# Capping the weight stream at three transfers in flight ahead of the up product of an encoder layer

## The chip, the cores and the metric

The kernel runs as one program on all 8 cores of one Trainium2 chip. The cores don't talk to each other: each computes 64 of the 512 positions of the sequence and loads its own copy of all that it needs. The metric is the device time of the slowest core in microseconds (us), as a median over runs. The trace is that of one profiled execution; where no core is named, it is core 2, the one with the longest span.

## The reference

One layer of a bidirectional encoder on x of 512 positions by 1024 columns, all in float32. Three token mixers run side by side, are gated and summed, and a gated MLP follows:

```
h = rmsnorm(x)
aq, ak, av, dq, dk, dv, dz, db, da, mq, gates = split(h @ w_in)
y_attn = windowed attention(aq, ak, av)          # |i - j| <= 128, relative bias, sink
y_dn   = gated DeltaNet, forward + backward      # chunks of 64, a chain over the chunks
y_mem  = cross attention(mq, rmsnorm(mem) @ w_kv)
merged = sum_b sigmoid(gate_b) * (y_b @ w_br_b)
x = x + merged @ w_out
h = rmsnorm(x)
a, b = split(dwconv3(h @ w_up) + bias)
x = x + (silu(a) * b) @ w_down                   # inner width 2816
```

## The kernel before

**The order of work.** `walk_order` writes one list of steps, `ORDER`, and every engine walks it. Its early part computes the keys and values of the DeltaNet for all positions (products `dn`), then the core's own columns (`zq`, `akv`, `am`, `mkv`). Its middle part interleaves the chunked DeltaNet (steps `decs`, `dec`, `levw`, `levy`, `uw`, `mn`, then `chain`), which are many small 64x64 matmuls on TensorE, with attention steps and with pieces of the products `gate` and `by`. Then come the branch product `bd`, the output product `wout`, the wide product `up` (five blocks of eight units), its narrow rest `ul`, and `down` (22 units).

**The weight stream.** All weights of the large products lie in HBM as 144 units of 128 partitions by 1024 float32 columns, 512 KB each, in the order of use. Units 0 to 77 belong to what stands ahead of the up product, units 78 to 117 to `up`, 118 to 121 to `ul` and 122 to 143 to `down`. SyncE (SP) issues every one of them with one DMA on its own queue, in `load_unit` (line 856), and each has the whole of 16 DMA engines. TensorE's products of the later part read the float32 units in place (lines 960 to 981); those of the early part go through splits into high and low parts by ScalarE and VectorE (lines 1528 and 1833).

**The ring.** A unit lands in a slot of a ring. The ring begins with 6 slots and is widened four times, when other tiles are dead: by 3 slots (`raw_hi`, unit 39), 7 (`raw_more`, unit 56), 3 (`raw_chain`, unit 72) and 7 (`raw_late`, unit 75), so it has 26 in the end. `RAW_PLACE[u]` gives a unit's slot, the unit that was there before, and how many units the slot has had; each slot has a semaphore `raw_loaded[slot]` that rises by 16 with every landing. Ahead of a unit SP waits until the unit before it in the slot has been used (`UNIT_DONE`), or, for the first unit of an added area, until that area is free (line 855). Nothing else holds it: when seven slots come free together, seven DMAs are issued one behind the other.

**SP's walk.** SP issues the first six units and the inputs, then walks `ORDER`. At the end of each unit's use it issues as many units as the ring then has room for. Between them, at the steps named in its loop, it issues the other transfers: the bias rows out to HBM and back as a band (lines 884 and 890), and the residual and the gain of the second norm, `xo` and `g_ffn` (lines 896 and 897), at the step `oT`. They stand in the same queue as the units. The result goes out at the end.

**TensorE** waits for a unit's semaphore ahead of its first use of that unit. Its program has 5912 weight loads and as many matmuls.

Of the kernel before, what the change touches and what calls it, by code (L numbers as in the profile page):

```python
# [70 lines left out]
RAW_N, HI_N = 6, 3  # L71
RAW_MORE = (3, 7, 3, 7)
# [343 lines left out]
G_FIRST, D_FIRST, U_OF, NTH, UNITS, LAST_USE, UNIT_DONE = {}, {}, {}, {}, [], [], []  # L416
# [35 lines left out]
def units_before(step):  # L452
    return sum(ends_unit(o) for o in ORDER[:ORDER.index(step)])


def ring_places(n, *more, units=range(len(UNITS))):

    queue, out, places_ = [(i, None, 0) for i in range(n)], {}, n
    for u in units:
        for since, added in more:  # L460
            if u == since:
                queue = [(places_ + i, None, 0) for i in range(added)] + queue
                places_ += added
        slot, before, nth = queue.pop(0)
        out[u] = (slot, before, nth + 1)
        queue.append((slot, u, nth + 1))
    return out
# [4 lines left out]
AREAS_FREE = (pieces("mkv", 1)[-1], max((("attn_o", 1), ("mout",)), key=ORDER.index), ("chain", OTHERS - 1), ("uw", 0))  # L472
RAW_SINCE = [units_before(st) + RAW_N + sum(RAW_MORE[:n]) for n, st in enumerate(AREAS_FREE)]
RAW_PLACE = ring_places(RAW_N, *zip(RAW_SINCE, RAW_MORE))
SPLIT_UNITS = [u for u in range(len(UNITS)) if u not in WHOLE]
HI_PLACE = ring_places(HI_N, units=SPLIT_UNITS)


SPLIT_NTH = {u: n + 1 for n, u in enumerate(SPLIT_UNITS)}

# [13 lines left out]
def encoder_layer(nc, W, out, stop=None):  # L494
# [7 lines left out]
    with ctx:  # L502
# [14 lines left out]
        def signal(name):  # L517
            return ctx.enter_context(nc.semaphore(name))
# [166 lines left out]
        raw_loaded = [signal(f"raw_loaded{i}") for i in range(RAW_N + sum(RAW_MORE))]  # L685
# [50 lines left out]
        def d_freed(f):  # L736

            return d_free[f % D_N], D_FREED_AT[f]
# [45 lines left out]
        def in_ring(place_, *areas):  # L784
            for area in areas:
                if place_ < area.shape[1]:
                    return area[:, place_, :]
                place_ -= area.shape[1]

        def raw_of(u):  # L790
            return in_ring(RAW_PLACE[u][0], raw, raw_hi, raw_more, raw_chain, raw_late)

        def lo_of(u):
            return w_lo[:, RAW_PLACE[u][0], :]

# [3 lines left out]
        def area_fills(n):  # L799

            return ([], [D_FIRST[("attn_o", 1)], D_FIRST[("mout",)]], [D_FIRST[("chain", OTHERS - 1)] + d for d in range(2)], [D_FIRST[("uw", 0)] + d for d in range(3)])[n]

        def wait_for_unit(engine, u):

            slot, _, nth = RAW_PLACE[u]
            engine.wait_ge(raw_loaded[slot], 16 * nth)
# [33 lines left out]
        def _(sync):  # L840
            ident = CONST_COLS["after"][0]

            def load_unit(u):
                slot, before, _ = RAW_PLACE[u]
                if before is not None:

                    name, value = UNIT_DONE[before]
                    sync.wait_ge(SIG[name], value)
                elif u in RAW_SINCE:

                    if RAW_SINCE.index(u) == 0:
                        sync.wait_ge(g_full, G_FIRST[("mkv", 1)] + MT)
                    else:
                        for f in area_fills(RAW_SINCE.index(u)):
                            sync.wait_ge(*d_freed(f))
                sync.dma_start(raw_of(u), W["stream"][u]).then_inc(raw_loaded[slot], 16)

            done = min(RAW_N, n_units)
            load_unit(0)
            for t in range(X_LOADS):  # L860
                n = min(X_LOAD, X_COLS - X_LOAD * t)
                sync.dma_start(xt[:, X_LOAD * t:X_LOAD * t + n], W["xs"][t, :, 0:n]).then_inc(x_in[t], 16)
            sync.dma_start(w_ba[:], W["w_ba"]).then_inc(ba_in, 16)
            for u in (1, 2):
                load_unit(u)
            sync.dma_start(cst[:, 0:ident], W["consts"][:, 0:ident]).then_inc(ident_in, 16)
            sync.dma_start(par[:], W["params"]).then_inc(params_in, 16)
            for u in range(3, done):
                load_unit(u)
# [40 lines left out]
        def _(pe):  # L910
# [86 lines left out]
            def product_piece(key, i, part_):  # L997
# [15 lines left out]
                if kind == "down":  # L1013
                    slot, _, nth = RAW_PLACE[u]
                    pe.wait_ge(raw_loaded[slot], 16 * nth)
                    down_tiles(banks[0], raw_of(u), k0, first, final).then_inc(g_full if final else unit_used, 1)
                    return
                if kind in OWN_KINDS:
                    slot, _, nth = RAW_PLACE[u]
                    if part_ == 0:  # L1020
# [1482 lines left out]
```

## Time and profile before

| | us |
|---|---|
| median of 2 runs (429.79 to 430.12) | 429.95 |
| profiled execution, its own time | 431.15 |
| profiled execution, span of the slowest core (core 2) | 429.3 |
| spans of the 8 cores | 415.8 to 429.3 |
| TensorE busy on core 2 | 388.8 (91%) |
| VectorE, ScalarE, GpSimd busy on core 2 | 204.2, 156.6, 70.8 |

The span runs from the first to the last instruction of a core; 1.85 us of the profiled execution's time lie around it. That execution took 1.20 us longer than the median. Busy time is that of the engine's instructions in the trace. A matmul's end is modelled, so TensorE can be called busy while it waits for little things, but where it shows as idle it did nothing.

### The profile page before, as it was taken

To read this page: it belongs to the slowest core of one execution; us is meant where nothing else is said; L and a number is where in the kernel's file an instruction comes from. 1 tells how busy PE (TensorE), PEld (TensorE's weight loads), DVE (VectorE), ACT (ScalarE), POOL (GpSimd) and SP (SyncE) were. 2 spreads that over 40 slices of the span, in tenths; PEclk is the share of its full clock that TensorE was granted. 3 is DMA by queue.
4 is the path that set the end of the run, shared out by engine and by line. 5 is a ranking of instruction groups with operands and counts; after the bars stand their busy time and mean duration, and the time that the engine had idled before them with its cause. 6 is when DMAs were issued, how large, how long until landed. Compare 5 with 4: busy or idle time off the path is not lost.

```text
span 429.3 us, 13500 instructions; the slowest of 8 cores (415.8 to 429.3 us)
## 1 busy us (share of the span) xinstructions
PE 388.8 (91%) x5912; PEld 237.2 (55%) x5912; DVE 204.2 (48%) x488; ACT 156.6 (36%) x344; POOL 70.8 (17%) x76
## 2 busy tenths in 40 slices
PE   0999999988998899969899998898799799999996
PEld 0667785584456676744477564565456444444531
DVE  2839978464158867514632834365032103332420
ACT  4735654584455353431352232010031124333410
POOL 2410000334205105408402700000000000000000
PEclk9999999995899999998999989899999899999999
DMA  7994335750462322593241419858999999999921
GB/s 204 315 307 161 102 98 148 202 190 2 143 221 81 101 71 82 161 242 108 68 134 50 148 54 262 330 163 250 315 327 334 328 319 325 338 338 301 362 111 26
DMA packets 23412, 83.95 MB, mean 196 GB/s; under 512 B 2595, under 2 KB 3387, under 8 KB 23227
## 3 DMA queue, kind: packets, MB, share of 16 engines
q1 hardware_dynamic: 23355, 83.10, 60.8%
q8 instruction: 47, 0.77, 0.8%
q14 instruction: 10, 0.08, 0.1%
HBM read 82.82 MB, written 0.27 MB: 194 GB/s over the span
## 4 chain that ended last, share of the span: by engine, by line
PE 74%; DVE 8%; issue 6%; DMA 5%; ACT 5%; POOL 1%; SPq 0%; DVEq 0%; POOLq 0%; ACTq 0%
PE g_bank L977 17%; PE g_bank L1065 10%; PE g_bank L981 9%; PE g_bank L960 4%; PE g_bank L967 4%; DMA bias<-bias_rows 3%; PE g_bank L1069 3%; PE d_bank L1134 3%; PE d_bank L1153 3%; PE d_bank L1138 2%; PE g_bank L969 2%; DMA xt<-in_xs 2%; PE d_bank L939 1%; PE d_bank L1209 1%; PE d_bank L947 1%
## 5 line engine op out<-in xcount | busy, mean ns | idle before, releaser
L1065 PE MATMUL g_bank<-hT_hi,w_hi 128*128 128x512 f32 x64 | 27.0, 422 | 9.7 <-ACT hT_hi L1649 9.1
L1833 DVE TENSOR_TENSOR w_lo<-raw,w_hi 128x1024 fp32r<-128x1024 f32 x18 | 23.9, 1326 | 21.3 <-ACT w_hi L1528 21.3
L977 PE MATMUL g_bank<-raw,ho 128*32 128x512 f32 x224 | 33.3, 659 | 0.0
L2182 DVE TENSOR_TENSOR wx<-d_bank,cst 128x256 f32<-128x256 f32 x50 | 19.1, 418 | 22.1 <-PE d_bank L1138 20.8
L2194 DVE TENSOR_TENSOR yx<-yx,d_bank 128x256 f32<-128x256 f32 x48 | 18.0, 415 | 23.8 <-PE d_bank L1153 23.4
L2266 DVE SCALAR_TENSOR_TENSOR u_c<-d_bank,par,u_c 128x64 f32<-128x64 f32 x44 | 9.5, 277 | 40.0 <-ACT u_c L1805 40.0
L1770 ACT COPY yx<-d_bank 128x256 f32<-128x256 f32 x25 | 9.3, 370 | 51.1 <-PE d_bank L1138 51.0
L1065 PE MATMUL g_bank<-hT_lo,w_hi 128*128 128x512 f32 x64 | 26.3, 411 | 1.0 <-DVE hT_lo L1965 1.0
L1065 PE MATMUL g_bank<-hT_hi,w_lo 128*128 128x512 f32 x64 | 26.4, 412 | 0.0
L1914 DVE SCALAR_TENSOR_TENSOR dnc<-dnq,par,dnc 128x512 f32<-128x512 f32 x32 | 24.1, 752 | 3.4 <-ACT dnc L1582 2.6
L1528 ACT CAST w_hi<-raw 128x1024 fp32r<-128x1024 f32 x18 | 18.9, 1049 | 13.1 <-DMA raw<-in_stream 7.6
L1134 PE MATMUL d_bank<-yx,nn 64*64 64x64 f32 x800 | 18.3, 226 | 5.2 <-DVE yx L2194 2.0
L1134 PEld LDWEIGHTS d_bank<-yx,nn 64*64 64x64 f32 x800 | 14.9, 136 | 14.7 <-issue 14.1
L1065 PEld LDWEIGHTS g_bank<-hT_hi,w_hi 128*128 128x128 f32 x64 | 12.7, 198 | 15.2 <-issue 11.4
L1153 PEld LDWEIGHTS d_bank<-wx,yx 64*64 64x64 f32 x768 | 14.5, 141 | 11.3 <-issue 8.6
L1805 ACT ACTIVATE u_c<-d_bank,par 128x64 f32<-128x64 f32 x44 | 14.2, 402 | 14.2 <-PE d_bank L950 14.2
L1153 PE MATMUL d_bank<-wx,yx 64*64 64x64 f32 x768 | 17.9, 232 | 1.4 <-ACT msc L1758 1.4
L981 PE MATMUL g_bank<-raw,he 128*32 128x256 f32 x224 | 18.5, 403 | 0.0
L1065 PEld LDWEIGHTS g_bank<-hT_lo,w_hi 128*128 128x128 f32 x64 | 12.6, 197 | 4.3 <-DVE hT_lo L1965 1.5
L977 PE MATMUL g_bank<-raw_more,hn 128*32 128x512 f32 x112 | 14.6, 593 | 0.0
L1065 PEld LDWEIGHTS g_bank<-hT_hi,w_lo 128*128 128x128 f32 x64 | 12.6, 197 | 3.0
L2381 POOL TENSOR_TENSOR dec<-g_slot,cst 128x512 f32<-128x512 f32 x5 | 6.2, 1239 | 46.0 <-PE d_bank L1194 41.6
(448 smaller groups left out, 816.8 us busy)
## 6 DMA issues: line engine op xcount, KB each, us to landing
raw<-in_stream SPq DMA_DIRECT2D x69, 512.0 KB, 4.6
raw_more<-in_stream SPq DMA_DIRECT2D x28, 512.0 KB, 12.4
raw_late<-in_stream SPq DMA_DIRECT2D x21, 512.0 KB, 12.1
raw_hi<-in_stream SPq DMA_DIRECT2D x17, 512.0 KB, 11.7
raw_chain<-in_stream SPq DMA_DIRECT2D x9, 512.0 KB, 12.3
xt<-in_xs SPq DMA_DIRECT2D x3, 516.0 KB, 8.5
cst<-in_consts SPq DMA_DIRECT2D x1, 1519.5 KB, 18.9
mx<-in_mem SPq DMA_DIRECT2D x1, 1024.0 KB, 8.1
```

The source lines that it names most:

```text
L960: last = mm(bank[OWN * h + q:OWN * h + q + 32, :], act_[:, kt, q:q + 32], w[:, 512 * h:512 * h + 512], start=first, stop=final)
L967: mm(bank[OWN * h + q:OWN * h + q + 32, 256:512], own[:, q:q + 32], w[:, 256 * h:256 * h + 256], start=first, stop=final)
L977: last = mm(bank[OWN * h + q:OWN * h + q + 32, :], own[:, q:q + 32], w[:, 512 * h:512 * h + 512], start=first, stop=final)
L981: last = mm(beside[32 * j:32 * j + 32, 0:256].rearrange("p (g c) -> p g c", g=2), borders, columns[:, j // 2, j % 2], start=first, stop=final)
L1065: last = mm(banks[0][:, :], w[:, k, :], x_[:, kt, :], start=start, stop=stop)
L1134: mm(banks[g][half_rows[p], i * CHUNK:(i + 1) * CHUNK], nn[r, b, h, :], yx[r, b, 1, h, :], start=True, stop=True)
L1153: last = mm(banks[p][half_rows[g], i * CHUNK:(i + 1) * CHUNK], w if final else y, y if final else w, start=True, stop=True)
L1528: copy(hi_of(u), raw_of(u)).then_inc(hi_made, 1)
L1833: v.tensor_tensor(lo_of(u), raw_of(u), hi_of(u).bitcast(F), ALU.subtract).then_inc(lo_made, 1)
L1914: ins = v.scalar_tensor_tensor(y, tap(j), param("conv", j * 12 + (c + 4) % 12), y, ALU.mult, ALU.add)
L2182: ins = v.tensor_tensor(w, heads(filled(f + g)[:, 0:256]), pairs, ALU.mult)
L2194: free(v.tensor_tensor(x_, x_, heads(filled(f + p)[:, 0:256]), ALU.subtract), f + p)
```

## The change

Ahead of each of the units 6 to 103, SP now also waits until the unit three before it has landed. 103 is the last unit that the full ring of 26 can hold when the first unit of the up product (78) is in use. Units 104 to 143 are issued as before, as the ring has room. Nothing else is changed: the same transfers in the same order, the same slots, the same work on all other engines.

```
+ON_THE_WAY, PACED = 3, range(RAW_N, U_OF[("up", 0), 0] + RAW_N + sum(RAW_MORE))
...
+                if u in PACED:
+
+                    slot_, _, nth_ = RAW_PLACE[u - ON_THE_WAY]
+                    sync.wait_ge(raw_loaded[slot_], 16 * nth_)
                 sync.dma_start(raw_of(u), W["stream"][u]).then_inc(raw_loaded[slot], 16)
```

## Rows read from the trace of the kernel before

**Rows 1.** The page: TensorE's line, and the queue of instruction transfers (packets, MB, share).
```profile
PE 388.8 (91%) x5912; PEld 237.2 (55%) x5912; DVE 204.2 (48%) x488; ACT 156.6 (36%) x344; POOL 70.8 (17%) x76
...
q8 instruction: 47, 0.77, 0.8%
```

**Rows 2.** Spans and mean granted TensorE clock of three cores.
```profile
core 1: 425.4 us, clock 0.972
core 2: 429.3 us, clock 0.968
...
core 7: 428.9 us, clock 0.963
```

**Rows 3.** Busy time by stretch (length, engines, granted clock, DMA share, GB/s), core 2.
```profile
197.00:256.00 59.00, 56.12 (x1198) 35.65 (x1195) 29.52 (x75) 19.30 (x59) 22.19 (x22) 0.97 0.29 95
290.00:340.00 50.00, 41.69 (x809) 26.92 (x809) 13.16 (x26) 7.21 (x15) 0.53 (x2) 0.97 0.96 310
340.00:405.00 65.00, 65.00 (x838) 29.56 (x832) 19.61 (x87) 23.31 (x64) 0.00 (x0) 1.00 1.00 326
```

**Rows 4.** TensorE's waits, core 2, 256 to 341 us: total, times, longest.
```profile
PE g_bank L981 <- issue: 3.6, 2, 2.1
PE d_bank L947 <- issue: 2.7, 1, 2.7
PE d_bank L1134 <- issue: 1.9, 1, 1.9
PE g_bank L967 <- issue: 1.2, 2, 1.0
```

**Rows 5.** TensorE's waits, core 7, 256 to 341 us: total, times, longest.
```profile
PE d_bank L1134 <- issue: 2.8, 1, 2.8
PE d_bank L947 <- issue: 1.9, 1, 1.9
PE g_bank L981 <- issue: 1.8, 1, 1.8
```

**Rows 6.** TensorE in order of time after one wait (start, length), core 2.
```profile
265.40 0.39 PE L1134 MATMUL d_bank<-yx,nn 64*64 64x64 f32 x10 [1.92 <-issue]
```

**Rows 7.** DMA queues: 257 to 262.9, 262.9 to 264.1, 197 to 256, 340 to 405.
```profile
q1 hardware_dynamic: 336, 1.25, 79.5%
...
q8 instruction: 1, 0.02, 5.8%
...
q8 instruction: 10, 0.16, 1.3%
...
q8 instruction: 7, 0.11, 0.9%
```

**Rows 8.** DMA issues (KB, median us to landing): 197 to 256, 290.8 to 292.2.
```profile
raw<-in_stream SPq DMA_DIRECT2D x7, 512.0 KB, 3.7
...
raw_chain<-in_stream SPq DMA_DIRECT2D x3, 512.0 KB, 7.0
```

**Rows 9.** SP in order of time, 256 to 320 us, core 2.
```profile
256.79 3.94 SPq L856 DMA_DIRECT2D raw_more<-in_stream  x7
...
293.76 4.10 SPq L856 DMA_DIRECT2D raw_late<-in_stream  x7
```

**Rows 10.** `xo`: its transfer (issued at 310.07 us), and its first reader.
```profile
xo<-in_x_res SPq DMA_DIRECT2D x1, 384.0 KB, 12.9
...
331.11 0.56 DVE L1946 TENSOR_TENSOR x<-g_bank,xo 128x384 f32<-128x384 f32 x1 [6.07 <-PE g_bank L969]
```

**Rows 11.** Unit 143 on core 2 (issued at 399.2), and matmuls of units 142, 143.
```profile
raw_hi<-in_stream SPq DMA_DIRECT2D x1, 512.0 KB, 13.8
...
423.22 1.90 PE L960 MATMUL g_bank<-raw_hi,act__147 128*32 128x512 f32 x16
```

**Rows 12.** The same on core 1 (unit 143 issued at 395.8).
```profile
raw_hi<-in_stream SPq DMA_DIRECT2D x1, 512.0 KB, 19.0
...
419.34 1.90 PE L960 MATMUL g_bank<-raw_hi,act__147 128*32 128x512 f32 x16
```

## The prediction

> **What bounds the kernel now.** I read the page first: TensorE is busy for 388.8 of 429.3 us [rows 1, 2], so time can only be gained where it stands still or runs at the lower clock. Then the busy time by stretch [rows 3]. From 197 to 256 us DMA is 0.29 busy and TensorE 56.12 of 59 us. From 340 to 405 us DMA is saturated (1.00, 326 GB/s) and TensorE has no idle time. Between, from 290 to 340 us, DMA is 0.96 busy and TensorE only 41.69 of 50. This is the stretch on which the change acts, with the one before it, since from 256.79 us on SP issues seven units at once, and seven more from 293.76 [rows 9].
>
> Then TensorE's waits in 256 to 341 us [rows 4]. The longest are put down to "issue": no semaphore ended them. On core 2 they are 3.6 + 2.7 + 1.9 + 1.2 = 9.4 us, on core 7 2.8 + 1.9 + 1.8 = 6.5 us [rows 5]. No weight is late in any of them. What ends them is seen in the queues. Queue q8 moved 47 packets of 0.77 MB, 16 KB each, for 2 x 5912 weight loads and matmuls [rows 1], one packet for about 252 of them: it brings TensorE its instructions. In the wait from 263.48 to 265.40 [rows 6] the only such packet begins after 262.9 and is over by 264.1, and in the 5.9 us before it none came, while the stream's own queue q1 moved 336 packets [rows 7]. So TensorE ran through the instructions it had, and the next 16 KB came late, during a burst of weights. Where the stream is thin, ten such packets came in 59 us [rows 7] and TensorE lost 2.88 us to everything together [rows 3]. From 340 to 405 us seven came under a full stream and TensorE lost nothing, since there 65 us hold only 838 matmuls [rows 3], and one packet lasts 9 us. So a long queue of weights costs only where the matmuls are short, and that is ahead of the up product.
>
> The Trainium skill, "Runtime: NRT & Kernel Launch", section "Instruction fetch mechanics", says that crossing a 16 KB boundary is mostly hidden. By that, next to nothing of the 9.4 us could be won by this change; the rows show the packet inside the wait, and I go by them.
>
> **The change, part by part.**
>
> *The wait on SP.* It adds 98 waits, for units 6 to 103. In the thin stretch a unit lands 3.7 us after its issue [rows 8] and seven are issued in 59 us, 8 us apart, so three before has long landed: cost nothing, covered by the ring's own wait for room. It begins to hold with the bursts.
>
> *The first burst (units 56 to 67).* Three go out as before, the fourth once the first has landed, some 5 us later. What is held back was wanted much later: the ring is filled far ahead of TensorE. The wait of 1.9 us on core 2 (2.8 on core 7) at line 1134 comes only 6.7 us after the first issue [rows 6, 9], so the same three units stand before that packet of instructions. Bounds: nothing saved, or all. I take a quarter: 0.5 us on core 2, 0.7 on core 7.
>
> *The later waits.* Lines 981, 947 and 967: 9.4 - 1.9 = 7.5 us on core 2; 981 and 947: 6.5 - 2.8 = 3.7 us on core 7 [rows 4, 5]. At 326 GB/s [rows 3] a unit is 524,288 B / 326 GB/s = 1.6 us of stream. From 290.8 to 297.9 us SP issues ten [rows 8, 9], of which the stream carries 7.1 / 1.6 = 4 in that time: six are left, 10 us of queue, where three are at most 4.8. If part of this queue stands ahead of an instruction packet, it becomes shorter. How long a packet waits no view shows, as its request isn't recorded. Bounds: nothing saved (the delay comes of busy engines, not of a long queue, and they stay busy), or all (as in 197 to 256 us). Three units in flight is nearer to the thin stretch's one than to six and more: I take two thirds, 5.0 us on core 2 and 2.5 on core 7.
>
> *Throughput.* It must not fall, as from 290 us on the stream runs without a break. Three units in the 3.7 us that one takes alone would be 1.57 MB / 3.7 us = 425 GB/s, more than the 326 that the stream reaches [rows 3, 8]. When a unit lands, two are still queued, 3.2 us of work, and the new one needs less than 3.7 - 1.6 = 2.1 us until its data move. Cost taken: nothing. If it does fall, the cover is the lead of the last unit. On core 2 it lands at 399.2 + 13.8 = 413.0 us and its matmuls, the second half of the 16, begin at 423.22 + 0.95 = 424.2: 11 us [rows 11]. On core 1 it lands at 395.8 + 19.0 = 414.8 and is wanted at 420.3: 5.5 us [rows 12]. TensorE's gain eats of this lead too, but is smaller than it.
>
> *Queued behind the waiting SP.* `xo` and `g_ffn` are issued once the units before them are, some microseconds later than now; but the bytes ahead of `xo` are the same, so it lands about where it does now, at 310.07 + 12.9 = 323.0, against its first reader at 331.1 [rows 10]. Cost nothing, with 8 us of cover, or 3 if TensorE is 5 us early. The band of the bias is issued behind three units that are not held. Units 104 on find a ring with room for several and are issued at once: the deep queue is back, beside long matmuls that don't feel it.
>
> *Clock.* From 290 to 340 us the granted clock is 0.97 [rows 3]: 0.03 x 50 / 0.5 = 3 us at 1.2 GHz instead of 2.4, which costs 1.5 us. It may go along with the idle time before it. Bounds: 0 to 1.5 us won on either core; I take 0 and keep the other for the range.
>
> **Sum.** Core 2: 429.3 - 0.5 - 5.0 = 423.8. Core 7: 428.9 - 0.7 - 2.5 = 425.7. Core 1 has 425.4 now and can't get longer than core 7 [rows 2]. The slowest span falls by 429.3 - 425.7 = 3.6 us. The profiled execution's own time was 431.15 and would be 427.5; the median of the runs lies 1.20 lower, at 429.95, and would be **426.3**.
>
> **The rivals.**
>
> *A. Nothing is gained (430.0).* The packet of instructions is late because the DMA engines are busy, whatever the length of the queue. For: the stream stays at its 310 GB/s in this stretch either way. The Trainium skill, "DMA: Bandwidth & Descriptors", section "Queues, rings and completion order", has each DMA engine go round the queues that have work, packet by packet. By that rule a request waits for a packet or so of q1 whether one unit or nine stand there. Against: 5.9 us without a packet while 336 of q1 went by, 21 on each of the 16 engines [rows 7], is more than one turn.
>
> *B. The paced stream is too slow (432.6 to 442.6).* Its place is units 74 to 103, thirty units in an unbroken stream, and its victim the last units of `down`. It decides where a paced unit costs more than 5.5 / 30 = 0.18 us above 1.6 on core 1, or 11 / 30 = 0.37 on core 2. If three in flight land every 6 us, 2.0 per unit, unit 143 comes 12 us later: core 1 ends at 425.4 + 12 - 5.5 = 431.9, core 2 at 429.3 + 1 = 430.3; 0.65 more is the time (431.15 - 429.3 - 1.20). If they take the 7.0 us of a burst of three [rows 8], 2.33 per unit, it is 22 us: core 1 at 441.9. For: that row. Against: it is of a queue that had been empty, in which a first unit's latency is included.
>
> *C. All of it is won (421.8).* Every wait goes and the clock's 1.5 us with it: core 7 at 428.9 - 6.5 - 1.5 = 420.9, core 2 at 418.4. Core 1, of 425.4 [rows 2], must win 4 us as well not to be the slowest; I put the slowest span at 421.2, 8.1 less than now. For: the thin stretch has no such wait. Against: the bursts still begin with three units, and the stream is still saturated.
>
> *D. The pacing doesn't hold.* A unit counts as on the way until its last engine reports; were fewer than three ever out where it matters, nothing would change (430.0). Rows 9 speak against it.
>
> **How the numbers follow.** The forecast (2 to 6 us won) gets 0.46, A with D 0.30, C with more than 6 us won 0.13, B 0.11. Predicted is the forecast's 426.3. The range goes down to C's 421.8 and up past A's 430.0 by 0.9 for a slight B, to 430.9; outside are half of C's tail and most of B. By more than 2% (8.6 us, about what a measurement here can tell from no change) the kernel is faster below 421.35: 0.07, C's far end. Slower above 438.5: 0.04, B's far end. Within: 0.89.
>
> **What the changed kernel's profile would show.** At the bursts SP's issues stand 1.5 to 1.7 us apart with 4.5 to 5.5 us to landing in place of 7 and more. In 256 to 341 us TensorE's "issue" waits fall from 9.4 to about 4 on core 2; if they stay above 8, A is right. DMA stays at or above 300 GB/s in 290 to 340; if it falls under 280, B is at work, and a wait for a unit would show at line 960. `xo`'s reader still waits for TensorE alone. Until 177 us nothing moves. The prediction is wrong if another core than 2 or 7 sets the end by a slower clock, or if the late packets had another cause than the stream.

## The result

The changed kernel takes 426.59 us in the median of its runs, the kernel before 428.60 us in the runs beside them. The ratio is 0.9951, with a 95% interval of 0.9931 to 0.9970: about 2.1 us less, a gain, and far inside 2%. The predicted 426.3 us lies 0.3 us beside the time, and that is in part luck. Forecast was a gain of 3.6 us from 429.95 (2 runs); the kernel before has 428.60 in the 42 runs here, and the gain is 2.1. So a starting time that was 1.35 us too high hides a gain that came out 1.5 us too small. The gain itself is what two things leave that the prediction did not have like this, and the rest of this document is about them. (All ratios here leave out executions in which one half of the chip ran disturbed; the medians of a few kernels hold some.)

The spans of three cores and the medians of the two dies, after:

```profile
core 1: 419.1 us, clock 0.988
core 2: 421.8 us, clock 0.984
...
core 7: 424.2 us, clock 0.978
die 0 (median of its cores): 420.4 us, clock 0.985
die 1 (median of its cores): 421.1 us, clock 0.979
```

Core 2 lost 7.5 us of its 429.3, core 7 lost 4.7 and core 1 lost 6.3 [rows 2]. The three fastest cores before had 415.8, 416.4 and 416.5 us, and now the fastest has 417.8. So the slow cores became faster and the fast ones slower; the mean over all eight fell only from 422.2 to 420.8 us (the kernel before, profiled once more, has 421.5).

**Where time was won.** TensorE's line of the page, and its waits on core 7 (the slowest) in 256 to 341 us: total, times, longest.

```profile
PE 384.3 (91%) x5912; PEld 234.4 (55%) x5912; DVE 204.9 (48%) x488; ACT 156.4 (37%) x344; POOL 71.1 (17%) x76
```

```profile
PE d_bank L1214 <- issue: 2.3, 2, 1.3
PE g_bank L986 <- issue: 1.9, 2, 1.6
PE d_bank L952 <- issue: 1.9, 1, 1.9
PE d_bank L1139 <- issue: 1.6, 2, 1.3
...
PE g_bank L972 <- issue: 0.2, 1, 0.2
```

All lines stand 5 further down than before: 986, 952, 1139 and 972 are 981, 947, 1134 and 967 of [rows 4, 5]. On core 7 the three lines of the prediction's sum have 5.4 us in place of 6.5 [rows 5], and line 1214 has 2.3 (before, as line 1209, 1.3). The same four lines on core 2 have 6.6 us in place of 9.4 [rows 4]. For a number that does not hang on one core I count, on every core, the waits of this stretch that end after a packet of queue q8. Their mean over the cores fell from 7.1 to 5.2 us. This count leaves out two waits of the kernel before whose packet ended only 1.0 and 0.9 us ahead of the matmul: the 2.8 us that stand first in [rows 5], and 1.6 us on core 5. With these and the shortest ones it is 8.0 before and 5.3 after. All of TensorE's idle time from 250 to 345 us fell from 9.5 to 6.8 us, by 2.6. With it TensorE's stretches at 1.2 GHz became shorter (19.1 to 16.2 us of the span in the mean, worth 1.5 us), and `down` begins at 393.3 us in place of 398.2: TensorE is 4.9 us early there. 2.6 us of it are idle time and 1.5 the clock; 0.8 stay without a name. Whether the change did the clock's part stays open: behind 256 us and ahead of `down` the time at 1.2 GHz fell from 4.4 us (once more 4.7) to 1.3, but with four in flight, where TensorE's idle time is nearly as short, it is 4.3.

**Where it was given back.** SP in order of time (start, length), core 7; two sevens that went out in 3.94 and 4.10 us on core 2 [rows 9] now take 9.58 and 11.19.

```profile
257.04 9.58 SPq L861 DMA_DIRECT2D raw_more<-in_stream  x7
...
295.38 11.19 SPq L861 DMA_DIRECT2D raw_late<-in_stream  x7
...
317.83 0.87 SPq L901 DMA_DIRECT2D xo<-in_x_res  x1
```

The DMA issues of 290 to 341 us (KB, median us to landing):

```profile
raw_late<-in_stream SPq DMA_DIRECT2D x7, 512.0 KB, 5.8
raw_more<-in_stream SPq DMA_DIRECT2D x7, 512.0 KB, 5.5
raw<-in_stream SPq DMA_DIRECT2D x6, 512.0 KB, 5.5
...
xo<-in_x_res SPq DMA_DIRECT2D x1, 384.0 KB, 6.2
```

And two of the stretches of [rows 3], for core 7 (before, TensorE was busy there for 41.73 us of the first at clock 1.00, with DMA at 0.94 and 298 GB/s):

```profile
290.00:340.00 50.00, 45.12 (x874) 27.67 (x872) 14.35 (x30) 9.87 (x22) 0.53 (x2) 1.00 0.86 288
340.00:405.00 65.00, 65.00 (x820) 28.76 (x816) 22.46 (x101) 24.21 (x69) 0.00 (x0) 1.00 0.97 313
```

With three units always on the way, each needs 5.5 us or more to land: 5.5 / 3 = 1.8 us per unit, and with the gaps of `xo` and `g_ffn`, 1.93 us from unit 75 to unit 103 in the mean of the cores (landing to landing, over 28 units). Before it was 1.68. In 300 to 340 us every core had DMA at 0.99 to 1.01 and 324 to 331 GB/s before; now it is 0.87 to 0.91 and 277 to 306. The stream therefore reaches unit 103 about 28 x 0.25 = 7 us later than it would have, and from there on it cannot catch up, as it is saturated in both kernels. Unit 143 lands at 415.5 us in the mean, before at 408.8. The end of TensorE's timeline on core 7:

```profile
416.73 1.07 PE L965 MATMUL g_bank<-raw_hi,act__147 128*32 128x512 f32 x8
419.00 1.07 PE L965 MATMUL g_bank<-raw_hi,act__147 128*32 128x512 f32 x8 [1.21 <-DMA raw_hi<-in_stream]
```

The wait in brackets is for unit 143, issued at 399.6 us and landed at 418.87, 19.3 us later. The last weight load starts 0.1 us after that landing on all eight cores. Before, the lead of that unit over its weight load was 4.9 to 10.6 us, 7.8 in the mean. The page's own chain has the transfer in it with 5% of the span, where before it had no share that the page lists:

```profile
PE g_bank L982 18%; PE g_bank L1070 10%; PE g_bank L986 9%; DMA raw_hi<-in_stream 5%; PE d_bank L1139 3%; PE d_bank L1158 3%; PE g_bank L1074 3%; PE g_bank L972 3%; PE d_bank L1143 2%; PE d_bank L944 2%; DMA xt<-in_xs 2%; PE g_bank L974 2%; PE d_bank L952 1%; PE d_bank L1214 1%; DVE dnc L1919 1%
```

So TensorE is 4.9 us early at `down`, the end is 1.4 us early in the mean, and 3.5 us went into waiting for the stream (`down` takes 23.2 us in place of 19.7, 2.5 of them as idle time of TensorE at line 965): **the kernel changed its bound at the end, from TensorE to DMA, on every core.**

### The profile page after: what moved, and what is told of

The parts are those of the page before. It is cut to its first block, busy times and chain, and to the rows that moved or that the text cites. A ratio compares the mean times of both kernels' runs of the same rounds, so it can differ in the third digit from the quotient of the medians.

```text
span 424.2 us, 13580 instructions; the slowest of 8 cores (417.8 to 424.2 us)
## 1 busy us (share of the span) xinstructions
PE 384.3 (91%) x5912; PEld 234.4 (55%) x5912; DVE 204.9 (48%) x488; ACT 156.4 (37%) x344; POOL 71.1 (17%) x76
## 4 chain that ended last, share of the span: by engine, by line
PE 73%; DVE 8%; DMA 6%; issue 6%; ACT 5%; SPq 1%; POOL 0%; DVEq 0%; ACTq 0%; POOLq 0%
PE g_bank L982 18%; PE g_bank L1070 10%; PE g_bank L986 9%; DMA raw_hi<-in_stream 5%; PE d_bank L1139 3%; PE d_bank L1158 3%; PE g_bank L1074 3%; PE g_bank L972 3%; PE d_bank L1143 2%; PE d_bank L944 2%; DMA xt<-in_xs 2%; PE g_bank L974 2%; PE d_bank L952 1%; PE d_bank L1214 1%; DVE dnc L1919 1%
## 5 line engine op out<-in xcount | busy, mean ns | idle before, releaser
L1838 DVE TENSOR_TENSOR w_lo<-raw,w_hi 128x1024 fp32r<-128x1024 f32 x18 | 24.2, 1343 | 19.8 <-ACT w_hi L1533 19.6
L982 PE MATMUL g_bank<-raw,ho 128*32 128x512 f32 x224 | 31.9, 640 | 0.0
L2187 DVE TENSOR_TENSOR wx<-d_bank,cst 128x256 f32<-128x256 f32 x50 | 19.1, 420 | 23.2 <-PE d_bank L1143 21.9
L1070 PEld LDWEIGHTS g_bank<-hT_hi,w_hi 128*128 128x128 f32 x64 | 12.7, 199 | 15.2 <-issue 11.3
L1810 ACT ACTIVATE u_c<-d_bank,par 128x64 f32<-128x64 f32 x44 | 14.2, 402 | 14.2 <-PE d_bank L955 14.2
L986 PE MATMUL g_bank<-raw,he 128*32 128x256 f32 x224 | 18.5, 403 | 0.0
```

Source lines behind the costliest of these rows:

```text
L982: last = mm(bank[OWN * h + q:OWN * h + q + 32, :], own[:, q:q + 32], w[:, 512 * h:512 * h + 512], start=first, stop=final)
L986: last = mm(beside[32 * j:32 * j + 32, 0:256].rearrange("p (g c) -> p g c", g=2), borders, columns[:, j // 2, j % 2], start=first, stop=final)
L1070: last = mm(banks[0][:, :], w[:, k, :], x_[:, kt, :], start=start, stop=stop)
L1810: ins = activation(u_c[:, c % 2, i, :], bank[:, i * T + 1:i * T + 1 + OWN], ACT.Identity, bias=param("ffn_bias", w), scale=param("ffn_conv ...
L1838: v.tensor_tensor(lo_of(u), raw_of(u), hi_of(u).bitcast(F), ALU.subtract).then_inc(lo_made, 1)
L2187: ins = v.tensor_tensor(w, heads(filled(f + g)[:, 0:256]), pairs, ALU.mult)
```

## The experiments

Theory: fewer units in flight shorten the waits for instructions, and three are too few to keep the 16 DMA engines busy. Rivals: the waits come of busy engines and not of the length of the queue; the lost pace has another cause; what was won came from elsewhere. Each changed kernel was profiled once. The columns: ratio of its time to that of the kernel before; means over the cores of the waits that end after an instruction packet, at the bias band (about 180 to 195 us) and in 256 to 341 us; all idle time of TensorE from 250 to 345 us, whatever ended it; us per unit over 75 to 103; lead of unit 143 over its weight load; mean span.

| kernel | ratio, 95% | band | 256-341 | idle | us/unit | lead | span |
|---|---|---|---|---|---|---|---|
| before | 1 | 3.5 | 7.1 | 9.5 | 1.68 | 7.8 | 422.2 |
| e12, before once more | | 3.3 | 7.3 | 9.1 | 1.68 | 7.2 | 421.5 |
| after (three) | 0.9951 (0.9931-0.9970) | 3.4 | 5.2 | 6.8 | 1.93 | 0.1 | 420.8 |
| e1, five | 0.9975 (0.9930-1.0019) | 3.3 | 6.3 | 8.3 | 1.69 | 7.8 | 420.5 |
| e2, four | 0.9914 (0.9873-0.9955) | 3.0 | 5.5 | 7.1 | 1.71 | 5.3 | 417.3 |
| e8, two | none, 443.1 us at least | 2.9 | 2.3 | 16.0 | 2.43 | 0.1 | 438.4 |
| e3, thin stream | 0.9800 (0.9720-0.9879) | 3.4 | 3.5 | 5.1 | 1.24 | 12.8 | 412.3 |
| e7, three up to unit 91 | 0.9878 (0.9827-0.9930) | 2.3 | 5.0 | 6.6 | 1.84 | 1.2 | 415.6 |
| e4, three, band alone | 0.9835 (0.9780-0.9890) | 0.0 | 4.7 | 6.3 | 1.93 | 0.1 | 412.6 |
| e5, four, band alone | 0.9836 (0.9784-0.9888) | 2.6 | 5.3 | 6.9 | 1.74 | 4.9 | 416.1 |
| e6, unpaced, band alone | 0.9952 (0.9916-0.9989) | 1.4 | 6.8 | 8.5 | 1.71 | 6.6 | 417.7 |
| e9, two then four, band alone | 0.9774 (0.9721-0.9827) | 1.6 | 4.0 | 7.0 | 1.72 | 0.7 | 414.1 |
| e10, three then four, band alone | 0.9822 (0.9773-0.9871) | 2.1 | 5.5 | 7.2 | 1.74 | 3.7 | 415.5 |
| e11, only the first burst, two | 0.9918 (0.9880-0.9956) | 3.1 | 3.0 | 6.5 | 1.71 | 0.1 | 417.3 |

The two columns of waits take waits of about 0.3 us and more. With the shorter ones, and with the two that the count leaves out, 256-341 reads 8.0 before, 7.6 before once more and 5.3 after. In e4 the first burst begins ahead of 256 us on some cores, and its waits are in the count.

**How far one profile carries.** The kernel before, unchanged, profiled again.

> The kernel before, unchanged, profiled a second time: how far do the readings move on which the comparisons rest? Readings of the first profile, as means over the eight cores: waits ended by an instruction packet 7.1 us in 256 to 341 us (2.5, 1.0 and 3.7 us in the three groups of packets: the 28th to 30th, 31st to 33rd, 34th to 38th) and 3.5 us at the bias band; 1.68 us per unit over units 75 to 103; lead of unit 143 over its weight load 7.8 us; mean span 422.2 us. Theory 1 (a long queue of weights makes the waits, and the mean over eight cores measures it): the waits come back within 1 us, at 6.1 to 8.1, with the last group at 3 or more, and the stream at 1.66 to 1.70. Theory 2 (where a packet falls against the bursts decides, and it moves from one execution to the next): the sum moves by more than 1 us, the last group by more than 1 us, since with only the first burst paced the last group was 1.1 us under a queue of 11 to 12 units. Then a difference of 1 us in the waits between two kernels with one profile each shows nothing by itself, and only the stream's pace, the lead and the ratios of the times do.

The sum came back at 7.3 (7.1), the pace at 1.68, the lead at 7.2 and the mean span at 421.5. But the groups of packets moved: 28th to 30th 3.7 (2.5), 31st to 33rd 1.1 (1.0), 34th to 38th 2.5 (3.7). So the sum can be compared between kernels, to half a microsecond (e6, which is not paced there either, has 6.8); the single groups cannot, to over 1 us. Theory 1 holds for the sum, theory 2 for the groups. TensorE's waits on core 1, the slowest of that run:

```profile
PE d_bank L1134 <- issue: 3.3, 1, 3.3
...
PE d_bank L947 <- issue: 1.3, 1, 1.3
```

**The number in flight.** Five and four in place of three; later two.

```
-ON_THE_WAY, PACED = 3, range(RAW_N, ...)
+ON_THE_WAY, PACED = 5, range(RAW_N, ...)     # e1;  4 in e2,  2 in e8
```

> The changed kernel with five units in flight in place of three. In the changed kernel all eight cores end on the stream: the last weight load of TensorE starts 0.1 us after unit 143 has landed, where before 5 to 11 us lay between, and units 75 to 103 land 1.93 us apart in place of 1.68. Theory 1 (a long queue delays TensorE's instruction packets; a queue of three in turn starves the DMA engines): with five the stream is back at about 1.7 us per unit, unit 143 has 3 us or more of lead again, the issue waits in 256 to 341 us lie between the two kernels, and the ratio to the kernel before is 0.985 to 0.993. Theory 2 (the packets came sooner only since the engines were less busy, 0.89 in place of 0.99 from 300 to 340 us): with five units the share is 0.97 or more, the waits are as long as before, and the ratio is 0.998 to 1.002.

> The changed kernel with four units in flight. Theory 1: 1.7 to 1.8 us per unit over units 75 to 103, waits nearer to the changed kernel's than with five, ratio to the kernel before 0.984 to 0.992, the best depth. Theory 2: DMA share 0.95 or more from 300 to 340 us, waits nearly as long as before, ratio 0.996 to 1.0.

> The changed kernel with two units in flight: the slow end of the prediction's rival B, made on purpose. A unit takes 3.7 us to land alone and 4 to 5 beside another, so the paced units land 2.1 to 2.5 us apart. From unit 75 to 103 that is 12 to 23 us more than the kernel before's 1.68, against 5 to 11 us of lead: all cores end on the stream with waits for units at line 965, and the time is 430 to 442. The issue waits of 256 to 341 us are below the changed kernel's 5.2 us of a core, under 3.5. If in flight or not made no difference to them, they are 5 or more here too.

Busy time in 290 to 340 us of the slowest core, with five, four and two (one fence each; the last two columns are DMA share and GB/s):

```profile
290.00:340.00 50.00, 42.72 (x812) 26.48 (x806) 13.81 (x28) 8.01 (x19) 0.53 (x2) 0.97 0.96 314
```

```profile
290.00:340.00 50.00, 47.01 (x807) 27.46 (x811) 12.32 (x26) 9.29 (x21) 0.53 (x2) 0.97 0.99 327
```

```profile
290.00:340.00 50.00, 35.61 (x648) 21.91 (x644) 9.76 (x17) 6.62 (x14) 0.53 (x2) 0.84 0.72 237
```

Four already carry what the unpaced kernel carries (327 GB/s here, 1.71 us per unit), and three and two do not. The waits fall with the depth: 7.1 and 7.3, 6.3, 5.5, 5.2, 2.3. With four the engines are as busy as before (0.99), and yet 1.6 us of waits and more are gone, so the number in flight counts by itself. With five the cost in pace is gone and nearly all of the gain too. With four there is gain at almost no cost, and its ratio of 0.9914 lies below that of three, though the intervals (0.9873 to 0.9955 and 0.9931 to 0.9970) overlap a little. With two the stream starves TensorE long before the end. Its waits on core 7, in 256 to 341 us and from 395 us on:

```profile
PE d_bank L952 <- DVE xn L1955: 14.2, 1, 14.2
...
PE g_bank L965 <- DMA raw_more<-in_stream: 3.5, 7, 1.5
PE g_bank L965 <- DMA raw_late<-in_stream: 3.3, 7, 0.8
```

The first is not a late weight but the end of a chain that starts with `xo`, the residual, which stands behind the paced units in SP's queue: issued at 327.9 us on core 7 (312.5 before), landed at 334.3. What its reader on VectorE waited for:

```profile
  DMA xo<-in_x_res: 19.1, 1
```

On all eight cores that reader starts when `xo` lands, and TensorE then stands still at line 952 for 9.9 to 14.2 us, 12.0 in the mean. The waits for units at line 965 come on top (7.8 us in the mean) and are rival B: on every core the last weight load starts 0.1 us after unit 143, so the stream sets the end. Its shortest run was 443.1 us.

**The stream made thin, the order left as it was.** From the kernel before; of units 63 to 71 and 82 to 103 only 64 of 1024 columns are loaded, so the products read old weights there.

```
-sync.dma_start(raw_of(u), W["stream"][u]).then_inc(raw_loaded[slot], 16)
+n = 64 if 63 <= u < 72 or 82 <= u < 104 else UNIT
+sync.dma_start(raw_of(u)[:, 0:n], W["stream"][u][:, 0:n]).then_inc(raw_loaded[slot], 16)
```

> The kernel before, not paced, but units 63 to 71 and 82 to 103 load only 64 of their 1024 columns, so the products read old weights there; the other units, TensorE's work and SP's waits are as before. If weights in flight cause the waits called issue, those at lines 967 and 947 (320 to 336 us) and at 981 about 272 us go from 0.9, 2.0 and 1.2 us (mean of the cores) to under 0.3 each, and what remains stands in the two bursts of full units (about 260 and 300 us); the last unit lands 20 us or more before its use, and the ratio to the kernel before is 0.985 to 0.992. The rival is that these waits belong to the program at these places (its operands or its branches): then lines 967 and 947 keep 0.7 and 1.5 us on each core with the stream thin, and the ratio is above 0.995.

Core 4, the slowest: the stretch, and TensorE's waits in 256 to 341 us.

```profile
290.00:340.00 50.00, 48.53 (x839) 27.86 (x832) 11.52 (x23) 10.35 (x23) 0.53 (x2) 1.00 0.53 169
```

```profile
PE d_bank L1135 <- issue: 2.8, 1, 2.8
PE g_bank L982 <- issue: 1.3, 1, 1.3
```

Where the units are thin the waits are nearly gone: packets 34 to 38 cost 0.7 us, in place of 3.7 and 2.5. The wait of 2.8 us at line 1135 belongs to units 56 to 62, which were still whole. At the band nothing changed (3.4 us), as nothing was changed there. This ties the waits to the stream of weights. The ratio of 0.9800, some 8.6 us, is what these units cost in all, and not through waits alone: TensorE's idle time falls by 4.4 us, and its stretches at 1.2 GHz fall from 19.1 to 11.7 us, worth 3.7. Of what these units cost, pacing can win back no more than that.

**Pacing let go earlier.** Only units up to 91 are paced.

```
-ON_THE_WAY, PACED = 3, range(RAW_N, U_OF[("up", 0), 0] + RAW_N + sum(RAW_MORE))
+ON_THE_WAY, PACED = 3, range(RAW_N, 92)
```

> The changed kernel with three in flight, but the pacing ends at unit 91 in place of 103, at about 331 us by SP's clock, where TensorE is about to leave the short matmuls. Theory: the stream loses 0.25 us per unit only over units 75 to 91, 4 us in place of 7, so unit 143 has 2 to 3 us of lead and no core ends on it; the waits stay as in the changed kernel but for line 952 about 327 us; ratio to the kernel before 0.988 to 0.994. The rival is that the lead goes all the same (a deep queue later doesn't win the lost time back, and TensorE is earlier): lead under 0.5 us, ratio 0.994 to 0.997.

Ratio 0.9878 where pacing up to 103 gives 0.9951, and the lead comes back to 0.1 to 3.3 us. The intervals (0.9827 to 0.9930 and 0.9931 to 0.9970) just don't touch, and the edit is twelve paced units fewer: pacing units 92 to 103 costs more than it brings. TensorE's short matmuls end at about 341 us; from there on a deep queue costs nothing, as the prediction had read from [rows 3].

**The bias band by itself.** The transfer of the band (1288 B rows, 528 of them) is issued ahead of unit 39, and unit 39 is held until it has landed. e4 has this with three in flight, e5 with four, e6 in the kernel before.

```
+                        sync.wait_ge(bias_out, 16)
                         ...
+                        sync.dma_start(bias[:], band).then_inc(bias_in, 16)
+                        sync.wait_ge(bias_in, 16)
```

> The changed kernel with the band of the bias (528 rows of 1288 B) issued ahead of unit 39 in place of behind unit 41, and unit 39 held until the band has landed. In both kernels TensorE loses 1.7 to 5.8 us of a core to issue waits from 182 to 194 us, when three units, the band and two more units are queued; pacing at three leaves that as it is. If the queue causes them, they fall under 1.5 us on every core, the band lands about 7 us after its issue in place of 14, GpSimd adds it 5 us sooner, and the ratio to the kernel before is 0.985 to 0.991, for the sooner end of the middle part moves the late stream forward too. The rival is that the band's 528 small rows alone delay an instruction packet: the waits stay above 2.5 us on the slow cores, and the ratio stays at the changed kernel's 0.995.

> The band of the bias ahead of unit 39 and alone, and four units in flight. With the band alone and three in flight the waits from 182 to 194 us were gone (0.0 on all cores), but every core still ended 0.1 us behind the stream, which ran at 1.86 to 2.04 us per unit from unit 75 to 103. Four units ran at 1.68 to 1.74. Theory 1: the two gains add up: no wait at the band, 4 us or more of lead for unit 143, ratio to the kernel before 0.970 to 0.981. The rival is that the lead of the last unit is used up again, TensorE now being 4 us earlier where the ring opens: lead under 1 us, ratio 0.981 to 0.985.

> The kernel before, without any pacing, with the band ahead of unit 39 and alone. If the queue of units and band makes those two waits, they are gone here too, and the ratio is 0.984 to 0.990, with the waits of 256 to 341 us as in the kernel before (7 us of a core in the mean). If it was the pacing of units 42 and 43 that helped, they stay at 2 to 5 us of a core, and the ratio is 0.993 or more.

In e4, the band's line and GpSimd's wait for it (core 2, the slowest), then TensorE's only wait in 176 to 200 us, and one of its waits at the end:

```profile
L856 SPq DMA_DIRECT2D bias<-bias_rows x1: 327/327/327, 176.5 to 176.5; - x1
...
  POOL bias L2373: 8.1, 1
```

```profile
PE d_bank L1156 <- ACT msc L1761: 1.4, 1, 1.4
...
PE g_bank L963 <- DMA raw_more<-in_stream: 0.8, 2, 0.6
```

Issued at 176.5 us, the band is in use at 183.9, 7.4 us later; in the kernel before on core 2 it was issued at 178.2 and in use at 192.2, 14.0 us later, behind three units. Before and after alike, TensorE loses some 3.5 us per core to late instruction packets there (in the changed kernel's core 7, 5.8 us in two waits). In e4 it lost none, on no core. But e5, e6, e9 and e10 have the same order there and lost 1.4 to 2.6 us. So the band alone takes away about half; that e4 had all of it belongs to that one execution. (e7, whose band is where it was, has only 2.3; there TensorE waited longer for GpSimd, which needs the band. With the waits for GpSimd added, the stretch costs 3.2 to 4.4 us in the nine profiles with the band where it was and 0.0 to 2.6 in the five with it alone.) So two things come with this edit, fewer late packets and a band that GpSimd has sooner, and no run here parts them. The ratios say what both are worth: 0.9951 to 0.9835 with three, 0.9914 to 0.9836 with four (these two intervals overlap a little), 1 to 0.9952 without pacing. That is 2 to 5 us for a step that the change did not touch.

**Two depths.** With the band alone: two (e9) or three (e10) in flight up to unit 71, four from there.

```
-slot_, _, nth_ = RAW_PLACE[u - ON_THE_WAY]
+slot_, _, nth_ = RAW_PLACE[u - (2 if u < 72 else 4)]    # e10: 3 if u < 72
```

> Each stretch with the depth that the runs so far point to: the band of the bias ahead of unit 39 and alone, two units in flight up to unit 71 (the stream has idle time ahead of unit 72), four in flight for units 72 to 103. Theory (the waits follow the queue's length, and the stream counts only where it never pauses): waits from 182 to 194 us 0 to 0.5 us of a core, those of units 56 to 71's burst 0.5 as with two in flight (1.7 in the changed kernel), those after 292 us 2 to 2.5 as with four, the stream at 1.7 us per unit from unit 75 on, unit 143 with 3 to 6 us of lead, and a ratio to the kernel before of 0.968 to 0.979. The rival is that two in flight make the stream late for unit 72 already, as it opens at about 287 us only if all before it has landed: unit 67 lands after 279 us, the lead is under 1 us, and the ratio is 0.981 or more.

> The same with three in flight up to unit 71. Theory: the band's waits 0 as with three and the band alone (with four they were 2.6 us of a core, as four units and more are issued at once when the band has landed), the first burst's 1.8, the rest as in the run beside it: a ratio of 0.972 to 0.981, 0.002 to 0.005 above that of two. The rival as there.

e9, the cores, and what a unit takes to land with four in flight (300 to 340 us):

```profile
core 4: 416.6 us, clock 0.974
...
die 0 (median of its cores): 413.9 us, clock 0.985
die 1 (median of its cores): 415.6 us, clock 0.981
```

```profile
raw_more<-in_stream SPq DMA_DIRECT2D x7, 512.0 KB, 6.9
```

That is one area of the ring; over units 78 to 102 of all cores the median is 6.5 us, and 6.5 / 4 = 1.6 us per unit is the pace of 326 GB/s: it is whole (1.72 us from landing to landing, with `xo` and `g_ffn` between). Its median of 418.59 us against 427.86 is the best of all; the ratio of 0.9774 (0.9721 to 0.9827) beats both kernels. Against e10 (0.9822) its intervals overlap, and TensorE's idle time is the same (7.0 and 7.2 us), so that two is better than three in the first burst is possible, not shown. e9 pays for it elsewhere: on five cores `xo` lands so late that its reader waits for it, and on three of them TensorE then loses 3.1 to 4.6 us ahead of the first matmul of `xn`, which the 4.0 us of the table don't hold.

**Only the first burst.** From the changed kernel: units 56 to 71 paced with two, nothing else.

```
-ON_THE_WAY, PACED = 3, range(RAW_N, U_OF[("up", 0), 0] + RAW_N + sum(RAW_MORE))
+ON_THE_WAY, PACED = 2, range(56, 72)
```

> The kernel before, but for units 56 to 71 at most two in flight; all else deep, the band where it was. The first burst's waits (about 262 and 271 us) fall from 2.5 to about 0.5 us of a core, all others stay (3.5 at the band, 4.7 after 280 us), unit 143 keeps 5 us or more of lead, ratio 0.992 to 0.997. If the packets of instructions came late there for another cause than these units, the waits stay at 2 or more and the ratio at 1.0.

Core 2, the slowest: the issues in 300 to 340 us, then TensorE's waits in 256 to 341 us, one of the last stretch, and what the reader of `xo` waited for.

```profile
raw_late<-in_stream SPq DMA_DIRECT2D x7, 512.0 KB, 19.6
```

```profile
PE d_bank L952 <- DVE xn L1955: 1.3, 1, 1.3
...
PE d_bank L1231 <- issue: 0.9, 1, 0.9
PE d_bank L1139 <- issue: 0.8, 1, 0.8
PE g_bank L972 <- issue: 0.7, 2, 0.5
...
PE g_bank L965 <- DMA raw_more<-in_stream: 1.1, 1, 1.1
...
  DMA xo<-in_x_res: 6.8, 1
```

This run seems to speak against the simple form of the theory. Eleven or twelve units stand in the queue from 300 us on and a unit needs 19 us and more, a longer queue than before, and yet the packet waits are 3.0 us, less than with three or four in flight everywhere. But the table's count doesn't hold all that the long queue costs. `xo` stands in it too, lands 19 us after its issue, and on all eight cores its reader starts within 0.1 us of the landing. TensorE waits for what follows from it (`xn`) at line 952, for 1.3 to 4.9 us, 2.6 in the mean, and on five cores it resumes within 0.1 us of the end of `xn`. This is the very place where the 38th packet cost 1.9 and 1.8 us in the two profiles of the kernel before, so what the packet alone would cost there can't be read. TensorE's whole idle time is 6.5 us, near the 6.8 of the changed kernel. What is left is packets 34 to 37: 0.3 us in the mean where they cost 2.1 and 0.9 before. That may be real, but a single group moves by as much between two executions. So whether a full and steady queue delays instructions less than a burst does is not shown, and the trace has no record of when a packet of instructions is asked for.

The first burst is clearer. Packets 28 to 30 cost 0.5, 0.6 and 1.0 us with two in flight (e8, e11, e9), 1.7 with three, 2.0 with four, 2.9 with five, and 2.5 and 3.7 with no limit. The lead is used up in e11 as well (0.1 us), since unit 67 lands at 282.5 us in the mean (277.0 before), and TensorE is 6.5 us early at `down`.

**Why three are too few.** From the packets' records of two cores between units 76 and 102, I counted how many of q1's packets are under way at a moment, one for each busy DMA engine: 15.8 in the mean before, 15.4 and 15.7 with four, 13.7 and 14.2 with three, 11.9 and 11.3 with two. With three it falls to 11 or fewer for a fifth of the time, but never to zero. SP's next issue comes 0.06 us after the landing that it waits for. So it isn't that the queue runs empty while SP is late: some engines have done their share of all units on the way, while a unit counts as landed only with its slowest engine. Pacing on a part of the engines' reports was not tried, so this is a reading of the trace, not a test.

**Where the expectations missed.** e1 had pace, lead and waits as expected, but its ratio of 0.9975 is neither in its 0.985 to 0.993 nor in the rival's range. e3 and e4 won more than expected. e5 and e6 kept waits at the band (2.6 and 1.4 us) where none were expected, and their ratios are higher than expected. e7's lead is 1.2 us and not 2 to 3. e8 took 443.1 us and more where 430 to 442 were expected, and its long wait for `xo` was not foreseen. e9's ratio is as expected, its lead of 0.7 us is the rival's. e10 (0.9822) lies just above its range. e11 kept no lead where 5 us were expected, and its packet waits behind 280 us went down where they were to stay.

## Why the prediction came out as it did

**What bounds the kernel, and what ends the waits: right.** The thin stream took away what lies under it, and two in flight took away nearly all of the first burst's.

**The wait on SP in the thin stretch: right.** Up to 177 us nothing moved (TensorE busy for 160.45 and then 159.62 of 177 us on core 7), and unit 55, the last ahead of the burst, lands at 249.0 us in the mean where it landed at 249.4.

**The first burst and the later waits: the sizes were wrong, in opposite ways.** A quarter was taken for the first burst; packets 28 to 30 went from 2.5 (once more 3.7) to 1.7 us, a third to a half. Two thirds were taken for the later waits; packets 31 to 38 went from 4.7 (once more 3.6) to 3.4, between a quarter and nearly nothing. Together 7.1 or 7.3 became 5.2 us, a gain of 2 us where on core 2 5.5 were forecast and on core 7 3.2. What failed is the comparison with the thin stretch: three in flight were put near to one, and they keep the engines at 0.89 busy, near to the full stream. The text had bounded this from both sides. Its A, that busy engines and not the queue's length delay the packet, does not hold as a whole, since four in flight have fewer waits at the same DMA share of 0.99; how far it holds for the later waits stays open (e11).

The Trainium skill, "DMA: Bandwidth & Descriptors", section "Queues, rings and completion order", lets each engine go round its queues and finish one packet before it turns. By that the depth would not matter. The runs disagree at the first burst, where two in flight left 0.5 and 0.6 us in place of 2.5 and 3.7, and where the queue is steadily full (e11) they don't decide. The Trainium skill, "Runtime: NRT & Kernel Launch", section "Instruction fetch mechanics", calls the crossing of a block mostly hidden; here it was some 11 us per core of 422 (3.6 at the band and 8.0 later, once more 3.6 and 7.6), so in this kernel the measurement decides against it.

**Throughput, "cost taken: nothing": the step that failed.** Its argument was that two queued units hold 3.2 us of work, more than the 2.1 us until the new one's data move. That is true of the queue as a whole and, as the packets' records read, wrong of its engines: two of 16 are idle in the mean. The term is 0.25 us per unit over 28 units, 7 us on the stream. It met a mean lead of 7.8, which the prediction had read rightly (11 us on core 2, 5.5 on core 1), and it met TensorE's 4.9 us. The text set them against each other ("TensorE's gain eats of this lead too, but is smaller than it") with a cost of zero in between. 7 + 4.9 is more than 7.8, and on every core nothing was left of the lead.

**Rival B** named the place, the victim and the point from which it decides: 0.18 us per unit above 1.6 on core 1, 0.37 on core 2. Measured were 0.31 and 0.37, so by these marks it decided. (The 1.6 us were the stream's pure pace; the kernel before needs 1.70 and 1.66 on these cores from landing to landing, with `xo` and `g_ffn` between, so the change itself cost 0.21 and 0.31. Without TensorE's gain core 2 would have kept some lead.) Its times (432.6 and more) did not come, since it let nothing be won: the stream's loss was covered by lead and gain, and took only 3.5 us of the latter. Forecast and B were both at work, and the time lies where the forecast's number is. Four in flight show about what the forecast's mechanism gives alone: 0.9914, or 3.7 us, of which three in flight keep 2.1.

**Queued behind the waiting SP: the cost was right, the cover was not.** Forecast were 323.0 us for `xo`'s landing and 8 us of cover, or 3 with TensorE 5 us early. On core 7 it lands at 317.83 + 6.2 = 324.0 us and its reader waits for TensorE alone:

```profile
  PE g_bank L974: 11.3, 2
```

But over the cores the time from the landing to the reader fell from 7.8 us in the mean to 1.7 (0.0 to 3.3), and on core 5 the landing is what the reader waited for. It cost nothing yet, as TensorE's next wait there is ended by a packet. With two in flight the same term costs 12.0 us (e8).

**The rest.** That the band's units aren't held was right, and 3.5 us stayed there. The clock in 290 to 340 us stayed at 0.97 on core 2 and at 1.00 on core 7; taken was nothing, with 1.5 us as a bound, and over the whole span the stretches at 1.2 GHz fell by 1.5 us worth in the mean. They differ from core to core by more (7.4 to 31.6 us before), so I don't put this down to the change. Of the signs named ahead: the issues stand 11.19 / 7 = 1.6 us apart, as said, with 5.5 to 5.8 us to landing on core 7, a little more than said; the packet waits on core 2 came to 6.6 and not 4; in 290 to 340 us DMA's 300 GB/s was missed by all eight cores (279 to 294) and the 280 by one, and the wait for a unit showed at line 965. These were the marks set for B.

## What to carry to other kernels

Before a queue is shortened, take what one transfer needs to land with n of them on the way, divide it by n, and compare it with the pace of the unbroken stream: here 5.5 / 3 = 1.8 and 6.5 / 4 = 1.6 us against the 1.6 us that a unit takes at 326 GB/s, and only the fourth keeps it. Look too at what else stands in the queue: the residual `xo` lost 6 of its 7.8 us of cover with three in flight, and stopped TensorE for 12.0 us with two. Two covers that are each long enough by themselves (a lead of 7.8 us against 7 us of stream, or against 4.9 us of TensorE) must be added up before either is called free. Hold a queue back only where its reader is sensitive, and let go as early as the lead of the last transfer asks: with the band alone in both, two in the burst and four behind it took 0.9774 of the time before, and four throughout 0.9836 (the intervals overlap, so the order of these two is not shown).

## What the hardware showed that was not expected

- 512 KB units landed every 2.43, 1.93, 1.71, 1.69 and 1.68 us with two, three, four, five and no limit in flight on all eight cores. That with three on the way two engines of 16 are idle in the mean was not expected.
- Instructions that come late cost TensorE some 11 us per core before the change, single waits of up to 3.3 us; a third of it beside one transfer of 528 short rows, which behind three units took about twice as long (14.0 us to its first use) as ahead of them (7.4).
- At the start of a burst the waits for instructions follow the number of units in flight: 0.5 to 1.0 us with two, 1.7 with three, 2.0 with four, 2.9 with five, 2.5 and 3.7 with no limit.
- The one small transfer that stands in the long queue pays too: behind some twelve units `xo` (384 KB) landed 18.5 to 19.8 us after its issue (e11), and 5.7 to 7.5 us after it with three or four in flight.
